# Filler products of the unit matrix in a two-block transformer kernel: TensorE's waits in four attentions and behind the last expert row

## The chip, the cores and the metric

The kernel runs on one core of a Trainium2 chip. The metric is the device time of one execution in microseconds (us). TensorE is called PE here, its weight loads PEld, VectorE DVE, ScalarE ACT, GpSimd POOL and SyncE SP, as in the profile.

## The reference: what is computed

Two transformer blocks run one after the other over 256 tokens of width 1024, all in float32.

```python
# first block
h = rmsnorm(x); proj = h @ w_in                      # convolution, q, k, v, two gates
x = x + (sigmoid(gc) * y_conv + sigmoid(ga) * y_attn) @ w_mix_out
x = x + cross_attention(rmsnorm(x), rmsnorm(mem))    # 4 heads of 256
x = x + peer_ffn(rmsnorm(x))                         # per token 128 rows of two expert tables
x = rmsnorm(x, final_g)
# second block, two layers
for l in range(2):
    proj = rmsnorm(x) @ w_in_2[l]
    main = pool_mixer(proj) if l == 0 else swa_sink_attention(q, k, v)   # 12 heads of 64
    mem_out = memory_attention(mq, mk, mv)                               # 4 heads of 64
    x = x + concat(main, mem_out) @ w_out_2[l]
    x = x + relu(rmsnorm(x) @ w_up[l]) ** 2 @ w_down[l]
```

The attention over pooled inputs of layer 0 is called "mema" in the kernel, the sliding-window attention of layer 1 "swa", and its memory attention "memb".

## The kernel before

Each engine has its own hand-written program, and semaphores tie them together. Dense weight products read float32 weights that ACT and DVE split into two rounded halves (`w_hi`, `w_lo`, lines L553 and L1407); PE multiplies them at L990 (256 tokens wide) and L1019 (512 columns wide). The small products of the attentions and the norms are plain float32.

The accumulation memory has eight banks. Four (`lin`) take the dense products in turn, four (`misc`) take everything else in turn, in the order of a list that `plan()` writes: whoever fills bank j again must wait until the use before it has been emptied. `fill_misc(key)` is that wait on PE, `misc_emptied` the same wait asked for by name, `lin_bank_free` the one for a `lin` bank.

`attention` on PE works head by head, two heads ahead with the scores. In round i it does the scores of head i+2 (s, L1101), an optional other piece of work (`fill`), the output product of head i-1 (`o`, L1114), and four or three transposes of head i's probabilities (T, L1137). T waits for `p_ready`, the normalised probabilities from DVE (L1563); `o` waits until ACT has copied the transposes out of their bank (L641). ACT does the exponentials (L628); the last of a head empties that head's score bank. DVE does the maxima (L1512, L1515), the normalisation, and takes a head's output out (L1582, L1583).

In mema the `misc` banks are shared with the pooling products (L1315): T of head 1 uses the bank that the scores of head 3 used just before. In swa, T of head i uses the bank of the output of head i-2.

The last expert row ends at L1268. Then DVE adds the sum to `x` (L1806), multiplies by the gain (L1864, which signals the point `xg`), the root of the norm is made, DVE builds a diagonal matrix of it (L1874, semaphore `root_ready`), and PE turns the block into features by eight products (`turn_block`, L1254). ACT and DVE split the result (L836, L1850) for the first dense product of the second block (L990). PE stands at `point(pe, "xg")` and then at `root_ready` meanwhile.

Of the kernel before, what the change touches and what calls it, by code (L numbers as in the profile page):

```python
# [16 lines left out]
P = 128  # L17
# [166 lines left out]
def build(nc, x_in, mem_in, mem2_in, wstream, experts, vecs_in, bc_in, final_g, rel_in, keys_in, pool_in,  # L184
# [3 lines left out]
    with ctx:  # L188
# [200 lines left out]
        def lin_bank(key):  # L389
            return banks[LIN[key] % 4]  # L390
# [22 lines left out]
        def misc_emptied(eng, key):  # L413
            eng.wait_ge(misc_free[MISC[key] % 4], MISC[key] // 4 + 1)
# [51 lines left out]
        def point(eng, name):  # L466
            eng.wait_ge(ready, POINTS.index(name) + 1)
# [472 lines left out]
        def _(pe):  # L940
            state = {"half": 0, "misc": 0}

            def fill_misc(key):

                assert MISC_ORDER[key] == state["misc"], key
                state["misc"] += 1
                j = MISC[key]
                if j >= 4:
                    pe.wait_ge(misc_free[j % 4], j // 4)
                return misc_bank(key)  # L950
# [6 lines left out]
            def half_chunk(by_feature, src, hi_made=None, lo_made=None, first=True, last=True, between=None):  # L957

                n = state["half"]
                state["half"] += 1
                name = CHUNKS[n // 2]
                i = CHUNKS[:n // 2].count(name)
                key = (name, 2 * (i % 2 if name.startswith("down") else i) + n % 2)
                if first:
                    lin_bank_free(key)
                hi, lo = w_hi[:, n % HI, :, :], w_lo[:, n % LO, :, :]  # L970
                pe.wait_ge(hi_ready, n + 1)
                for r in range(2):
                    if r and between:
                        between()
                    for turn, (w, a) in enumerate(((hi, op_hi), (lo, op_hi), (hi, op_lo))):
                        if r == 0 and turn == 1:
                            pe.wait_ge(lo_ready, n + 1)
                        for kc in range(KC):

                            if r == 0 and turn == 0 and hi_made:  # L980
                                hi_made(kc)
                            if r == 0 and turn == 2 and lo_made:
                                lo_made(kc)
                            part_, tokens_ = slice(r * P, (r + 1) * P), slice(r * HW, (r + 1) * HW)

                            start = turn == 0 and kc == 0 and first and (r == 0 or last)
                            stop = turn == 2 and kc == KC - 1 and last
                            l, m = (w[:, kc, part_], a[:, src, kc, :]) if by_feature \
                                else (a[:, src, kc, part_], w[:, kc, :])
                            mm = pe.matmul(lin_bank(key)[:, tokens_], l, m, start=start, stop=stop,  # L990
                                           skip_group_check=not (first and last))
                mm.then_inc(half_done, 1)
# [98 lines left out]

                return dict(hi_made=made(norm_hi), lo_made=made(norm_lo))

            def attention(kind, items, group, lag, scores, values, fill=()):
                def s(u):
                    b = fill_misc(("S", kind, u))
                    for qb in range(TB):
                        pairs = scores(u, qb)
                        for n, (l, r) in enumerate(pairs):
                            seen = seen_keys(kind, qb)  # L1100
                            mm = pe.matmul(b[:, qb * S:qb * S + seen], l, r[:, 0:seen], start=(n == 0),  # L1101
                                           stop=(n == len(pairs) - 1))
                    mm.then_inc(misc_full, 1)

                def first_query(kb):
                    return kb if seen_keys(kind, 0) == P else 0

                def o(i):
                    misc_emptied(pe, ("T", kind, i))
                    b = fill_misc(("O", kind, i))  # L1110
                    for e, part_ in enumerate(values(i)):
                        for kb in range(2):
                            q0 = first_query(kb) * P
                            mm = pe.matmul(b[:, e * S + q0:(e + 1) * S], part_(kb),  # L1114
                                           prob_t[:, (ITEM0[kind] + i) % 2, kb * S:(kb + 1) * S - q0],
                                           start=(kb == 0), stop=(kb == 1))
                    mm.then_inc(misc_full, 1)

                for i in range(min(lag, items)):
                    for g in range(group):  # L1120
                        s(i * group + g)
                for i in range(items):
                    if i + lag < items:
                        for g in range(group):
                            s((i + lag) * group + g)
                    if i < len(fill) and fill[i]:
                        fill[i]()
                    if i:
                        o(i - 1)
                    r = (UNIT0[kind] + i * group) % 4  # L1130
                    pe.wait_ge(p_ready, TB * (ITEM0[kind] + i + 1))
                    b = fill_misc(("T", kind, i))

                    for kb in range(2):
                        for qb in range(first_query(kb), TB):
                            at = kb * S + (qb - first_query(kb)) * P
                            mm = pe.transpose(b[:, at:at + P], prob[:, r, qb, kb * P:(kb + 1) * P], ident)  # L1137
                    mm.then_inc(misc_full, 1)
                o(items - 1)
# [59 lines left out]
            for j in range(4):  # L1199
# [4 lines left out]
                      lambda h, qb: [(q_cross[:, 2 * h + e, qb * P:(qb + 1) * P], k_cross[:, 2 * h + e, :])  # L1204
                                     for e in range(2)],
                      lambda h: [lambda kb, e=e: v_cross[:, kb, (2 * h + e) * P:(2 * h + e + 1) * P]
                                 for e in range(2)])
            for h in range(CROSS_HEADS):
                misc_emptied(pe, ("O", "cross", h))
            product_and_norm(0, "co", "ffn")  # L1210
# [80 lines left out]

            pe.wait_ge(early_lo, 1)
            point(pe, "xg")
            pe.wait_ge(root_ready, TB * ROOTED.index("mixa") + 2)
            for mm in turn_block(1, x_gained):
                mm.then_inc(misc_full, 1)
# [22 lines left out]
            def two_pools():  # L1319
# [5 lines left out]
            attention("mema", MEM_HEADS, 1, 2,  # L1325
                      lambda h, qb: [(mq_half[:, h % 2, h // 2, qb * P:(qb + 1) * P], memk[:, 0, h // 2, :])],
                      lambda h: [lambda kb: memv[:, 0, kb, (h // 2) * P:(h // 2 + 1) * P]],
                      [lambda: half_chunk(True, 0), two_pools, lambda: pool_block(0, 2)])
            for j in range(3):
                pool_block(1, j)  # L1330
            for h in range(MEM_HEADS):
# [28 lines left out]
            def swa_scores(u, qb):  # L1360

                if qb == 0 and u % 4 == 0:
# [3 lines left out]

            attention("swa", SWA_HEADS, 1, 2,
                      swa_scores,
                      lambda u: [lambda kb: v_swa[:, kb, (u // 6) * P:(u // 6 + 1) * P]])
            point(pe, "q3")  # L1370
            attention("memb", MEM_HEADS, 1, 2,
                      lambda h, qb: [(q_swa[:, h % 2, SWA_TILES + h // 2, qb * P:(qb + 1) * P],
                                      memk[:, 1, h // 2, :])],
                      lambda h: [lambda kb: memv[:, 1, kb, (h // 2) * P:(h // 2 + 1) * P]])
            for u in range(SWA_HEADS):
                misc_emptied(pe, ("O", "swa", u))
            for h in range(MEM_HEADS):
# [734 lines left out]
```

## Time and profile before

| | |
|---|---|
| median of 3 runs | 1768.34 us (1768.28 to 1770.21) |
| profiled execution, its own time | 1769.53 us |
| its span | 1767.7 us |
| PE busy | 1528.3 us (86%) |
| DVE busy | 1088.9 us (62%) |
| ACT busy | 744.8 us (42%) |
| mean granted clock of PE | 0.979 of full |

The granted clock has two values in the trace: 1.00 (2.4 GHz) and 0.50 (1.2 GHz). PE busy counts pipelined matmuls, so it is no measure of how full the array is. The span lies 1.8 us under the execution's own time.

### The profile page before, as it was taken

To read this page: it belongs to the slowest core of one execution; us is meant where nothing else is said; L and a number is where in the kernel's file an instruction comes from. 1 tells how busy PE (TensorE), PEld (TensorE's weight loads), DVE (VectorE), ACT (ScalarE), POOL (GpSimd) and SP (SyncE) were. 2 spreads that over 40 slices of the span, in tenths; PEclk is the share of its full clock that TensorE was granted. 3 is DMA by queue.
4 is the path that set the end of the run, shared out by engine and by line. 5 is a ranking of instruction groups with operands and counts; after the bars stand their busy time and mean duration, and the time that the engine had idled before them with its cause. 6 is when DMAs were issued, how large, how long until landed. Compare 5 with 4: busy or idle time off the path is not lost.

```text
span 1767.7 us, 20782 instructions
## 1 busy us (share of the span) xinstructions
PE 1528.3 (86%) x7978; PEld 1146.3 (65%) x7978; DVE 1088.9 (62%) x1959; ACT 744.8 (42%) x1386; POOL 253.0 (14%) x273
## 2 busy tenths in 40 slices
PE   7999999998997777777777777787999998789999
PEld 7998989987883322222222232265899887679987
DVE  5468646764586666667676765457544568744454
ACT  5544555343453333433333333243454355445532
POOL 0000000000024333333333343300000000000000
PEclk9999999999999999999999999998999999899999
DMA  6744444453389999999999999932455644024563
GB/s 246 248 173 143 145 142 159 170 172 96 145 319 420 422 421 422 421 421 421 421 414 422 417 414 422 420 127 67 147 179 182 194 168 143 1 77 185 191 191 119
DMA packets 71042, 442.10 MB, mean 250 GB/s; under 512 B 7031, under 2 KB 9343, under 8 KB 25504
## 3 DMA queue, kind: packets, MB, share of 16 engines
q0 software_dynamic: 36864, 268.45, 36.7%
q1 hardware_dynamic: 30208, 163.59, 26.8%
q10 hardware_dynamic: 3872, 8.75, 1.4%
q8 instruction: 63, 1.03, 0.2%
q14 instruction: 35, 0.29, 0.0%
HBM read 439.70 MB, written 2.63 MB: 250 GB/s over the span
## 4 chain that ended last, share of the span: by engine, by line
PE 57%; DMA 24%; DVE 11%; ACT 5%; issue 3%; POOL 0%; ACTq 0%; SPq 0%; DVEq 0%; POOLq 0%
PE banks L990 27%; DMA arena<-experts,xn 24%; PE banks L1019 16%; PE banks L1268 7%; DVE w_lo L1407 2%; DVE arena L1798 2%; PE banks L1114 1%; PE banks L1101 1%; PE banks L1056 1%; ACT xn L823 1%; DVE arena L1994 1%; ACT xn L827 1%; ACT op_hi L578 1%; ACT xn L816 1%; ACT w_hi L553 1%
## 5 line engine op out<-in xcount | busy, mean ns | idle before, releaser
L1268 PE MATMUL banks<-arena,xn 128*128 128x512 f32 x1024 | 481.0, 615 | 160.0 <-ACT xn L827 160.0
L1407 DVE TENSOR_TENSOR w_lo<-raw,w_hi 128x2048 fp32r<-128x2048 f32 x154 | 352.2, 2289 | 263.7 <-PE banks L990 130.1
L1268 PEld LDWEIGHTS banks<-arena,xn 128*128 128x128 f32 x1024 | 188.3, 193 | 450.6 <-ACT xn L827 257.7
L1798 DVE CUSTOM_DVE_ANT_0 arena<-arena,banks 128x1024 f32<-128x1024 f32 x256 | 312.1, 1219 | 213.6 <-DMA arena<-experts,xn 213.2
L553 ACT ACTIVATE w_hi<-raw 128x2048 fp32r<-128x2048 f32 x154 | 293.3, 1911 | 159.4 <-PE banks L1019 131.6
L526 POOL DMA_INDIRECT arena<-experts,xn x256 | 244.9, 957 | 434.2 <-PE banks L1268 382.2
L990 PE MATMUL banks<-op_hi,w_hi 128*128 128x256 f32 x1520 | 221.5, 287 | 2.3 <-ACT op_hi L578 2.3
L990 PE MATMUL banks<-op_hi,w_lo 128*128 128x256 f32 x1520 | 214.3, 284 | 9.2 <-DVE w_lo L1407 9.2
L990 PE MATMUL banks<-op_lo,w_hi 128*128 128x256 f32 x1520 | 214.1, 284 | 0.0
L816 ACT ACTIVATE xn<-xn,stat 128x2 f32<-128x2 f32 x128 | 37.8, 295 | 395.0 <-DVE xn L1798 391.9
L990 PEld LDWEIGHTS banks<-op_hi,w_hi 128*128 128x128 f32 x1520 | 198.6, 193 | 8.4 <-ACT op_hi L578 4.3
L990 PEld LDWEIGHTS banks<-op_hi,w_lo 128*128 128x128 f32 x1520 | 195.8, 192 | 11.0 <-DVE w_lo L1407 11.0
L990 PEld LDWEIGHTS banks<-op_lo,w_hi 128*128 128x128 f32 x1520 | 196.9, 193 | 0.0
L513 POOL TENSOR_TENSOR stat<-stat,small 128x2 f32<-128x2 f32 (+1 forms) x12 | 7.8, 650 | 902.0 <-DVE stat L1425 879.6
L1019 PE MATMUL banks<-w_hi,op_hi 128*128 128x512 f32 x448 | 122.5, 396 | 6.5 <-DVE op_lo L1583 3.1
L1019 PE MATMUL banks<-w_lo,op_hi 128*128 128x512 f32 x448 | 121.5, 394 | 0.0
L1019 PE MATMUL banks<-w_hi,op_lo 128*128 128x512 f32 x448 | 121.5, 393 | 0.0
L1019 PEld LDWEIGHTS banks<-w_hi,op_hi 128*128 128x128 f32 x448 | 84.4, 191 | 25.2 <-issue 8.2
L1019 PEld LDWEIGHTS banks<-w_hi,op_lo 128*128 128x128 f32 x448 | 85.4, 191 | 18.0
L1019 PEld LDWEIGHTS banks<-w_lo,op_hi 128*128 128x128 f32 x448 | 85.0, 190 | 17.9
L827 ACT ACTIVATE xn<-consts,xn 128x128 f32<-128x128 f32 x256 | 88.7, 394 | 4.2
L823 ACT ACTIVATE xn<-xn 128x1 f32<-128x1 f32 x256 | 61.4, 286 | 4.2
(224 smaller groups left out, 1149.3 us busy)
## 6 DMA issues: line engine op xcount, KB each, us to landing
raw<-wstream SPq DMA_DIRECT2D x154, 1024.0 KB, 5.3
arena<-experts,xn POOLq DMA_INDIRECT x256, 13.3
xn<-mem_in ACTq DMA_DIRECT2D x2, 1024.0 KB, 4.9
scratch<-scratch ACTq DMA_DIRECT2D x1, 1536.0 KB
x<-x_in SPq DMA_DIRECT2D x2, 512.0 KB, 4.5
arena<-scratch ACTq DMA_DIRECT2D x1, 1024.0 KB, 7.2
arena<-keys_in ACTq DMA_DIRECT2D x1, 1024.0 KB, 5.5
out_dram<-x SPq DMA_DIRECT2D x4, 256.0 KB, 2.0
```

Source lines behind the costliest of these rows:

```text
L526: pool.indirect_dma_start(rows[:, k % GSLOTS, :], None, experts, bass.IndirectOffsetOnAxis(ap=expert[:, k // PAIRS, at:at + 1], axis=0))\
L553: act.activation(w_hi[:, n % HI, :, :], raw[:, n % RAW, :, :], ACT.Copy).then_inc(hi_ready, 1)
L578: e = act.activation(op_hi[:, buf, t, :], misc_bank(("xT", n, j))[:, f * S:(f + 1) * S], ACT.Copy, scale=gain(gain_)[:, t:t + 1])
L816: act.activation(gact[:, s:s + 2], dots[:, s:s + 2], ACT.Gelu, scale=stats("ffn")[3][:, k // PAIRS:k // PAIRS + 1]).then_inc(gelu_ready, 1)
L823: act.activation(wact[:, s + e:s + e + 1], gact[:, s + e:s + e + 1], ACT.Copy, scale=weight[:, k // PAIRS, at:at + 1]).then_inc(wact_ready, 1)
L827: act.activation(diag[:, s + e, :], ident, ACT.Copy, scale=wact[:, s + e:s + e + 1])\
L990: mm = pe.matmul(lin_bank(key)[:, tokens_], l, m, start=start, stop=stop, skip_group_check=not (first and last))
L1019: mm = pe.matmul(lin_bank(key), a[:, src, k0 + kc, tb * P:(tb + 1) * P], w[:, :, kc, :], start=start, stop=stop, skip_group_check=True)
L1056: mm = pe.matmul(b[:, f * S + tb * P:f * S + (tb + 1) * P], src[:, tb, at:at + P], root_diag[:, tb, :], start=True, stop=True, skip_group_ ...
L1268: mm = pe.matmul(sums[:, n, :], diag[:, s, :], rows[:, s, D + n * CW:D + (n + 1) * CW], start=(at == 0), stop=(at == PAIRS - 1), skip_grou ...
L1407: dve.tensor_tensor(w_lo[:, n % LO, :, :], raw[:, n % RAW, :, :], w_hi[:, n % HI, :, :].bitcast(F32), ALU.subtract).then_inc(lo_ready, 1)
L1798: dve.tensor_tensor_reduce(u, u, token_rows[k // PAIRS][:, :, :], 1.0, 0.0, ALU.mult, ALU.add, dots[:, s:s + 1]).then_inc(dot_ready, 1)
```

## The change

A helper `keep_clock(b, n)` issues n float32 products of the 128 by 128 unit matrix with itself into the first 128 columns of bank b, where the real work that follows overwrites them. It is called at three kinds of places: in each `o` (3 products in cross, mema, swa and memb), ahead of T in chosen rounds (cross 3; mema 28 and 9; swa 5, 13 and 16; memb 4), and 22 times between `xg` and the turn of the last block. Since the filler writes the bank, the wait for the bank now stands ahead of the filler, and the other wait of the same step behind it.

```diff
+            def keep_clock(b, n):
+
+                for _ in range(n):
+                    pe.matmul(b[:, 0:P], ident, ident, start=True, stop=True, skip_group_check=True)
+
+            def attention(kind, items, group, lag, scores, values, fill=(), spare=None, spare_out=0):
+                spare = spare or {}
...
                 def o(i):
+                    b = fill_misc(("O", kind, i))
+                    keep_clock(b, spare_out)
                     misc_emptied(pe, ("T", kind, i))
-                    b = fill_misc(("O", kind, i))
...
                     r = (UNIT0[kind] + i * group) % 4
+                    b = fill_misc(("T", kind, i))
+                    keep_clock(b, spare.get(i, 0))
                     pe.wait_ge(p_ready, TB * (ITEM0[kind] + i + 1))
-                    b = fill_misc(("T", kind, i))
...
-                                 for e in range(2)])
+                                 for e in range(2)], spare={0: 3}, spare_out=3)
...
             point(pe, "xg")
+            lin_bank_free(("ina", 0))
+            keep_clock(lin_bank(("ina", 0)), 22)
             pe.wait_ge(root_ready, TB * ROOTED.index("mixa") + 2)
...
-                      [lambda: half_chunk(True, 0), two_pools, lambda: pool_block(0, 2)])
+                      [lambda: half_chunk(True, 0), two_pools, lambda: pool_block(0, 2)], {1: 28, 2: 9}, 3)
...
+                      spare={0: 5, 1: 13, 3: 16}, spare_out=3)
...
+                      spare={0: 4}, spare_out=3)
```

PE's instructions behind the last expert row, before the change. L1268 is the last row's product, L1254 the turn, L990 the first dense product.

```order
L1268 MATMUL banks1<-arena,xn 128x512 [waits diag_ready]
L1268 MATMUL banks1<-arena,xn 128x512
L1254 MATMUL banks2<-arena 128x128 [waits root_ready,ready,early_lo]
L1254 MATMUL banks2<-arena 128x128 x3
L1254 MATMUL banks3<-arena 128x128 x4
```

The same place after the change, where the turn has become line L1262 and the filler is L1097.

```order
L1276 MATMUL banks1<-arena,xn 128x512 [waits diag_ready]
L1276 MATMUL banks1<-arena,xn 128x512
L1097 MATMUL banks0<-consts 128x128 [waits lin_free0,ready,early_lo]
L1097 MATMUL banks0<-consts 128x128 x21
L1262 MATMUL banks2<-arena 128x128 [waits root_ready]
L1262 MATMUL banks2<-arena 128x128 x3
L1262 MATMUL banks3<-arena 128x128 x4
```

The 22 products stand behind the wait for `ready` (the point `xg`) and ahead of the wait for `root_ready`.

PE's instructions in mema before the change, from the output product of head 0 to the transposes of head 2. `misc_free1` is the semaphore of the bank that T of head 1 shares with the scores of head 3.

```order
L1114 MATMUL banks2<-arena,memv 128x256 [waits misc_free0]
L1114 MATMUL banks2<-arena,memv 128x256
L1137 MATMUL banks2<-consts,arena 128x128 [waits misc_free1,p_ready]
L1137 MATMUL banks2<-consts,arena 128x128 x3
L1315 MATMUL banks3<-arena 128x256 [waits misc_free2]
L1315 MATMUL banks3<-arena 128x256
L1114 MATMUL banks3<-arena,memv 128x256 [waits misc_free3,misc_free1]
L1114 MATMUL banks3<-arena,memv 128x256
L1137 MATMUL banks2<-consts,arena 128x128 [waits misc_free0,p_ready]
```

The same stretch after the change (L1122 is `o`, L1145 is T, L1325 the pooling product).

```order
L1122 MATMUL banks2<-arena,memv 128x256 [waits misc_free0]
L1122 MATMUL banks2<-arena,memv 128x256
L1097 MATMUL banks2<-consts 128x128 [waits misc_free1]
L1097 MATMUL banks2<-consts 128x128 x27
L1145 MATMUL banks2<-consts,arena 128x128 [waits p_ready]
L1145 MATMUL banks2<-consts,arena 128x128 x3
L1325 MATMUL banks3<-arena 128x256 [waits misc_free2]
L1325 MATMUL banks3<-arena 128x256
L1097 MATMUL banks3<-consts 128x128 [waits misc_free3]
L1097 MATMUL banks3<-consts 128x128 x2
L1122 MATMUL banks3<-arena,memv 128x256 [waits misc_free1]
```

The wait for the bank, `misc_free1`, moved from T to the first of the 28 products.

PE's instructions in swa after the change, from the output product of head 2 to the scores of head 6 (L1108). Before, the transposes L1137 waited for `misc_free0` and `p_ready` at once and nothing stood between them and the output product.

```order
L1122 MATMUL banks3<-arena 128x256 [waits misc_free1]
L1122 MATMUL banks3<-arena 128x128
L1097 MATMUL banks2<-consts 128x128 [waits misc_free0]
L1097 MATMUL banks2<-consts 128x128 x15
L1145 MATMUL banks2<-consts,arena 128x128 [waits p_ready]
L1145 MATMUL banks2<-consts,arena 128x128 x2
L1108 MATMUL banks2<-arena 128x128 [waits misc_free1]
L1108 MATMUL banks2<-arena 128x128
L1108 MATMUL banks2<-arena 128x256 x2
L1097 MATMUL banks3<-consts 128x128 [waits misc_free2]
L1097 MATMUL banks3<-consts 128x128 x2
```

The 16 products wait for the bank that DVE empties when it has taken the output of head 1.

## Rows read from the trace of the kernel before

**Rows 1.** The page, part 4: the chain that ended last, by engine.

```profile
PE 57%; DMA 24%; DVE 11%; ACT 5%; issue 3%; POOL 0%; ACTq 0%; SPq 0%; DVEq 0%; POOLq 0%
```

**Rows 2.** Windows behind the last row: stretch, length, busy (instructions) per engine, clock, DMA.

```profile
1167.60:1170.80 3.20, 0.04 (x1) 0.00 (x0) 2.58 (x4) 1.62 (x3) 0.36 (x1) 1.00 0.00 0
1170.80:1177.60 6.80, 4.52 (x21) 4.55 (x22) 3.38 (x12) 3.28 (x11) 0.74 (x2) 0.50 0.66 251
```

**Rows 3.** Timeline there: start, length, instruction, and in brackets idle time with releaser.

```profile
1166.62 1.02 PE L1268 MATMUL banks<-arena,xn 128*128 128x512 f32 x2
1169.07 1.23 DVE L1864 TENSOR_TENSOR arena<-x,arena 128x1024 f32<-128x1024 f32 x1
...
1173.08 3.75 PE L1254 MATMUL banks<-arena 128*128 128x128 f32 x16 [5.44 <-DVE arena L1874]
1174.31 0.62 ACT L836 ACTIVATE op_hi<-banks,vecs 128x128 fp32r<-128x128 f32 x2 [2.83 <-PE banks L1254]
...
1176.48 1.70 PE L990 MATMUL banks<-op_hi,w_hi 128*128 128x256 f32 x8
```

**Rows 4.** Timeline of PE at 496 us: four float32 products, 128 columns wide.

```profile
496.63 1.06 PE L1214 MATMUL banks<-arena 128*128 128x128 f32 x8
```

**Rows 5.** Windows in mema, columns as in rows 2.

```profile
1211.70:1217.10 5.40, 0.00 (x0) 0.00 (x0) 3.96 (x12) 1.09 (x5) 0.00 (x0) 0.50 0.64 193
1217.10:1222.00 4.90, 4.58 (x12) 3.24 (x12) 4.23 (x13) 1.73 (x4) 0.00 (x0) 0.50 0.00 0
...
1225.40:1232.20 6.80, 6.11 (x17) 4.62 (x16) 2.89 (x7) 0.60 (x1) 0.00 (x0) 0.50 0.01 4
```

**Rows 6.** Timeline in mema.

```profile
1209.09 1.10 PE L1114 MATMUL banks<-arena,memv 128*128 128x256 f32 x4 [0.83 <-ACT arena L641]
...
1216.47 0.46 ACT L628 ACTIVATE arena<-banks,nmax 128x256 f32<-128x256 f32 x1
...
1217.17 1.09 PE L1137 MATMUL banks<-consts,arena 128*128 128x128 f32 x4 [6.98 <-ACT arena L628]
...
1223.72 0.66 PE L1137 MATMUL banks<-consts,arena 128*128 128x128 f32 x4 [1.98 <-DVE arena L1563]
...
1230.27 4.16 PE L1315 MATMUL banks<-arena 128*128 128x256 f32 x14
```

**Rows 7.** Windows behind cross, in swa and behind memb, columns as in rows 2.

```profile
436.90:440.30 3.40, 3.40 (x10) 2.63 (x9) 0.00 (x0) 0.00 (x0) 0.00 (x0) 0.50 0.00 0
...
1501.90:1508.70 6.80, 5.43 (x20) 4.89 (x21) 5.31 (x18) 2.44 (x10) 0.00 (x0) 0.50 0.00 1
...
1510.70:1514.50 3.80, 0.00 (x1) 0.00 (x0) 3.53 (x10) 0.00 (x0) 0.00 (x0) 1.00 0.00 0
...
1536.00:1542.80 6.80, 5.99 (x17) 4.79 (x18) 3.13 (x10) 0.66 (x2) 0.00 (x0) 0.50 0.01 2
...
1556.50:1559.90 3.40, 3.38 (x8) 2.75 (x9) 0.00 (x0) 0.00 (x0) 0.00 (x0) 0.50 0.00 0
```

**Rows 8.** Timeline in swa.

```profile
1506.84 0.62 DVE L1512 TENSOR_REDUCE nmax<-banks 128x1 f32<-128x128 f32 x2 [1.21 <-PE banks L1101]
...
1513.04 0.43 DVE L1583 TENSOR_TENSOR op_lo<-banks,op_hi 64x256 fp32r<-64x256 f32 x1
...
1514.50 0.55 PE L1137 MATMUL banks<-consts,arena 128*128 128x128 f32 x3 [3.80 <-DVE arena L1563]
...
1517.13 1.65 PE L1114 MATMUL banks<-arena 128*128 128x256 f32 x4
...
1523.38 0.92 PE L1114 MATMUL banks<-arena 128*128 128x256 f32 x4 [0.52 <-ACT arena L641]
...
1525.79 0.92 PE L1114 MATMUL banks<-arena 128*128 128x256 f32 x4
...
1531.30 0.92 PE L1114 MATMUL banks<-arena 128*128 128x256 f32 x4
...
1534.40 0.92 PE L1114 MATMUL banks<-arena 128*128 128x256 f32 x4 [1.85 <-ACT arena L641]
```

More of the change, by code:

```diff
@@ L1092, in normed @@
                 return dict(hi_made=made(norm_hi), lo_made=made(norm_lo))
-            def attention(kind, items, group, lag, scores, values, fill=()):
+            def keep_clock(b, n):
[3 more added lines that the diff above has]
+                spare = spare or {}
                 def s(u):
@@ L1368, in _ @@
                       swa_scores,
-                      lambda u: [lambda kb: v_swa[:, kb, (u // 6) * P:(u // 6 + 1) * P]])
+                      lambda u: [lambda kb: v_swa[:, kb, (u // 6) * P:(u // 6 + 1) * P]],
+                      spare={0: 5, 1: 13, 3: 16}, spare_out=3)
             point(pe, "q3")
@@ L1373, in _ @@
                                       memk[:, 1, h // 2, :])],
-                      lambda h: [lambda kb: memv[:, 1, kb, (h // 2) * P:(h // 2 + 1) * P]])
+                      lambda h: [lambda kb: memv[:, 1, kb, (h // 2) * P:(h // 2 + 1) * P]],
+                      spare={0: 4}, spare_out=3)
             for u in range(SWA_HEADS):
```

## The prediction, made before the changed kernel ran

> **What bounds the kernel now.** I read the page's chain of work that ended last first: PE carries 57% of it, and all of the second block's dense products hang on PE in order [rows 1]. So what delays PE behind the last row or in an attention moves the end by as much, unless another engine was later. Then I read windows of the granted clock. It stands at 0.50 (1.2 GHz) for 6.8 us behind the last row [rows 2], from 1211.7 to 1222.0 and again from 1225.4 to 1232.2 in mema [rows 5], for 6.8 us early in swa, 6.8 us from swa's end into memb, and for 3.4 us behind cross and behind memb [rows 7]. Each time PE had stood idle just before: 5.44 us behind the last row [rows 3], 6.98 us in mema [rows 6]. In swa PE idled 3.80 us with the clock still at 1.00 [rows 7, 8], so not every wait is answered at once. Last I read the timeline at the waits for what each one ends on, since a product put ahead of a wait is free only if the engine could have been busy in it.
>
> **The price of one filler.** In the order of instructions the turn of a block is 1+3+4 = 8 products; the trace has 16 records for it [rows 3]. A plain float32 product is two records, so is a filler. At full clock eight records take 1.06 us [rows 4] and three, transposes of the same width, 0.55 after a wait [rows 8]. Five more cost 0.51, so 0.10 each by the difference and 0.13 by 1.06/8, which counts the last one's tail; I take 0.114, a filler 0.23. At half clock 16 take 3.75 us [rows 3] and four 1.09 us [rows 6], so 0.22 each, a filler 0.44. Then 22 fillers are 5.0 us (half clock 9.7), 28 are 6.4 (12.3), 16 are 3.6 (7.0), 9 are 2.0, 3 are 0.7.
>
> The Trainium skill (TensorE: Matmul & The Clock Gate, Back-to-back issue gap) gives about 81 ns for a 128-column weight load and matmul in a stream; by it a filler of two would be 0.16 us and 22 of them 3.6 us. The trace has its own duration, 0.11 a record, and that is used.
>
> **Behind the last row (A).** The fillers wait for the point xg, which comes when L1864 ends, 1169.07 + 1.23 = 1170.30, not when the last row ends at 1167.6. The turn could start at 1173.08 [rows 3]. Of PE's wait only 2.8 us lie behind xg, and 22 fillers are 5.0 us: they end at 1175.3, 2.2 us late, at full clock. The clock fell at 1170.8 [rows 2], half a microsecond after they begin; PE has then been idle 2.7 us, so I expect the fall still. The shortest stretch at half clock with PE at work is 3.4 us [rows 7]; for that long a filler costs 0.44, so 7.7 are done where full clock does 14.8, which adds 1.6 us: 3.8 us late. Given back: the turn then runs at full clock. ACT began 1.23 us after the turn (1174.31), behind four records, 0.4 us cheaper now, and L990's first eight took 1.70 us [rows 3] where four 128x256 records of twice the passes take 1.10 [rows 6]; I count 0.7 in all. A is +1.5 without a fall, +3.1 with it; at half clock throughout +6.9. I take +3.1.
>
> **mema (B).** The wait of 6.98 us before the transposes of head 1 (T1) ended on ACT L628, the exponentials of head 3, at 1216.47 + 0.46 = 1216.93 with the reading of the sum behind it [rows 6]. That is the release of T1's bank, and the change puts it ahead of the 28 fillers. They cannot run in the idle 1210.2 to 1217.1; they begin at 1217.17, where T1 began, with the clock at 0.50 [rows 5]. It was back at 1222.0: until then 4.8 us give 11 fillers, the other 17 cost 3.9, so T1 is at 1225.9, 8.7 us late. From there all at full clock: T 0.45, a pooling block 0.86 (four records of 128x256, 1.10 less the overlap [rows 6]), 3 fillers 0.7, output 0.86, 9 fillers 2.0: T2 at 1230.8 where it was at 1223.72. Two rounds of T and ACT's copy (1.35) and output (0.86) end at 1235.2, where the last pooling products began at 1230.27. Those 14 records took 4.16 us [rows 6], mostly at half clock; at 0.22 they are 3.3. They end at 1238.5 for 1234.4: B is +4.0. With the fillers at full clock throughout it is 1.7, at half throughout 7.6. DVE's part of the round hides behind PE now; before, it set T2 (1.98 us of wait).
>
> **swa and memb (C).** T1's 13 fillers (3.0 us) do fit its wait, because its bank is free early; I expect no fall at 1501.9, and DVE's wait of 1.21 us for the scores goes: -1.2. T3's 16 wait until DVE has taken head 1's output (1513.04 + 0.43 = 1513.47), 1.03 us before T3 could start: 3.6 us of filler make it 2.6 late [rows 8]. The output product of head 3 followed T3 by 2.63 us at half clock (1517.13 - 1514.50); at full clock with its 3 fillers 2.34. So it stands at -1.2 + 2.6 - 0.3 = +1.1. Then the 3 fillers of each round: output to output is 2.41 us when PE never waits (1523.38 to 1525.79), 14.17/5 = 2.83 on average up to 1531.30; with fillers PE alone needs 3.1. Five rounds add 1.3: +2.4. The wait of 1.85 us before the next output [rows 8] swallows 0.8: +1.6. The 6.8 us at half clock from 1536.0 [rows 7] held 5.99 us of PE work, 3.0 too many; some of it lay beside DVE, and I count 2.3 back: -0.7. The 3.4 us at half clock at 1556.5 are dense products on the path, 1.7 back, since no idle of PE is long enough ahead of them. C is -2.4. The uncertain piece is PE's 2.8 us of idle before T3's fillers: if the clock falls there, +1.6 and C is -0.8.
>
> **Cross.** Three fillers make T0 about 0.4 us late; DVE's waits absorb it. The half clock at 436.9 stays: no filler stands in PE's last idle before it. Zero, between -1.7 (no fall) and +0.4.
>
> **Sum.** 3.1 + 4.0 - 2.4 = +4.7 against the profiled execution's own 1769.53 us gives 1774.2; that execution lies 1.2 us over the median of the runs, so 1773.0.
>
> **Rivals.** *The forecast itself (0.52)* holds +4.7 and, with the clock falling at T3 too (0.2 of the 0.52), +6.3 and 1774.6. *No fall behind the last row or at T3 (0.25)*: 1.5 + 4.0 - 2.4 = +3.1, 1771.4. For it: 2.7 us of idle is less than any wait here that a fall answered; against: the fall came at 1170.8 with PE idle only 3.2 us. *The fillers do not lift the clock, or keep missing it (0.10)*: A 6.9 or B 7.6 in place of my values, 1776 to 1781. *Full clock through all three stages (0.05)*: A 1.5, B 1.7, C -2.4, +0.8, 1769.1. Against it stands the idle of 7 us in mema that nothing fills. The Trainium skill (the same page, Part 1) says that activity releases the throttle and idleness brings it back; by that rule alone this case would hold, and the rule agrees with the idle ahead of each half-clock stretch. *Faster (0.08)*: the fillers run inside the waits after all, from 1167.7 and 1210.2. Then A is -0.7, B about -2.5 (the outputs and pooling products from 1225.4 on at full clock), C about -4.4 with T3's fillers hidden: -7.6, 1760.7. It decides when a bank is emptied by PE's arrival; the timeline says it is not at T1, and that would have to be another semaphore's wait. It also holds in part if a filler is one record.
>
> **Numbers.** This kernel's measurement tells 0.2% (3.5 us) from no change, so 1764.8 to 1771.9 is "same". The forecast and the slow rival give slower 0.62, and the no-fall case splits, mostly same: slower 0.65, same 0.27, faster 0.08. The range 1769.5 to 1776.5 leaves out the far ends of both.
>
> **What would show it.** L1097 has about twice as many records as products, 0.11 or 0.21 apart. The turn (L1262) starts at 1175 to 1177 and no longer waits for root_ready. In mema the first of 56 records starts at 1217 plus the shift, behind L628, and T2 has no wait. T3 in swa starts 3.6 us after L1583's end, and output to output is 3.1. The half clock at the seam of swa and memb and behind memb is gone. I am wrong if the fillers of mema start right behind the output of head 0, if a filler is one record, or if the clock at T1 is back much sooner or later than 4.8 us after they begin.

## The result: 0.3% slower, and the profile after

| | before | after |
|---|---|---|
| median | 1769.86 us (1768.28 to 1772.24, 8 runs) | 1775.82 us (1773.38 to 1776.63, 8 runs) |
| profiled execution, its own time | 1769.53 us | 1775.92 us |
| its span | 1767.7 us | 1774.1 us |
| mean granted clock of PE | 0.979 | 0.990 |

The ratio is 1.0031, with a 95% interval of 1.002 to 1.0042. The clock rose, as a filler is there to make it, and the time rose with it. The page of the changed kernel gives its span, PE's busy time, and the shares of the chain that ended last, by engine:

```profile
span 1774.1 us, 21439 instructions
PE 1551.6 (87%) x8322; PEld 1178.9 (66%) x8322; DVE 1089.6 (61%) x1959; ACT 744.7 (42%) x1386; POOL 253.0 (14%) x273
PE 58%; DMA 24%; DVE 10%; ACT 4%; issue 3%; POOL 0%; ACTq 0%; SPq 0%; DVEq 0%; PEldq 0%; POOLq 0%
```

PE has 23.3 us more of busy time, in a span that is 6.4 us longer. Where those 6.4 us lie is read from the lengths of seven stages, taken in both traces between the same instructions:

| stage, from, to | before | after | difference |
|---|---|---|---|
| upstream: start, end of the last row's products | 1167.64 | 1168.07 | +0.4 |
| A: end of the last row, third pass of the first dense product | 11.34 | 11.92 | +0.6 |
| between: third pass, first score of mema | 16.21 | 16.21 | 0.0 |
| B: first score of mema, 13th product L1019 of "outa" | 43.45 | 48.18 | +4.7 |
| dense: to the first score of swa | 252.94 | 254.59 | +1.7 |
| C: first score of swa, 13th product L1019 of "outb" | 69.34 | 68.35 | -1.0 |
| tail, to the end | 206.80 | 206.79 | 0.0 |

Of the differences, only B's is larger than what a stage moves by between traces that leave it as it was (under "The order of the waits without fillers").

**Behind the last row.** PE's timeline of the changed kernel: start, length, engine, line, operation, records, and in brackets the idle time before and what ended it. It answers to [rows 3].

```profile
1164.37 3.70 PE L1276 MATMUL banks<-arena,xn 128*128 128x512 f32 x8 [1.19 <-ACT xn L827]
1170.83 5.15 PE L1097 MATMUL banks<-consts 128*128 128x128 f32 x44 [2.76 <-issue]
1175.82 1.95 PE L1262 MATMUL banks<-arena 128*128 128x128 f32 x16
1177.52 1.67 PE L990 MATMUL banks<-op_hi,w_hi 128*128 128x256 f32 x8
1179.99 1.12 PE L990 MATMUL banks<-op_lo,w_hi 128*128 128x256 f32 x8
```

DVE's product with the gain, which signals xg:

```profile
1169.50 1.23 DVE L1876 TENSOR_TENSOR arena<-x,arena 128x1024 f32<-128x1024 f32 x1
```

The 22 products are 44 records, 0.117 us each. They begin 0.1 us behind xg (1169.50 + 1.23 = 1170.73), and PE idles 2.76 us ahead of them. The turn has no wait left: it starts when the last filler is done, 7.75 us after the row's end where it was 5.44, so 2.3 late. In return it runs at full clock. Before, the third pass of the first dense product stood here, 5.89 us behind the turn of [rows 3]:

```profile
1178.97 1.12 PE L990 MATMUL banks<-op_lo,w_hi 128*128 128x256 f32 x8
```

That is 1178.97 - 1173.08, and after it is 1179.99 - 1175.82 = 4.17: 1.7 us are given back. All of it lies in the turn itself: L990 follows its start by 1.70 us (1177.52 - 1175.82) and did by 3.40 (1176.48 - 1173.08). L990's first eight records take 1.67 us now and took 1.70.

**mema.** The same view, where [rows 6] stood before:

```profile
1210.03 0.94 PE L1097 MATMUL banks<-consts 128*128 128x128 f32 x6 [0.68 <-ACT arena L641]
1210.80 1.03 PE L1122 MATMUL banks<-arena,memv 128*128 128x256 f32 x4
1218.11 9.16 PE L1097 MATMUL banks<-consts 128*128 128x128 f32 x56 [6.28 <-ACT arena L628]
1227.11 0.60 PE L1145 MATMUL banks<-consts,arena 128*128 128x128 f32 x4
1229.95 2.17 PE L1097 MATMUL banks<-consts 128*128 128x128 f32 x18
1231.96 0.60 PE L1145 MATMUL banks<-consts,arena 128*128 128x128 f32 x4
1236.47 3.19 PE L1325 MATMUL banks<-arena 128*128 128x256 f32 x14
1241.54 1.16 PE L1019 MATMUL banks<-w_hi,op_hi 128*128 128x512 f32 x4 [1.89 <-DVE op_lo L1922]
```

ACT's timeline at the end of that idle:

```profile
1217.51 0.47 ACT L628 ACTIVATE arena<-banks,nmax 128x256 f32<-128x256 f32 x1
```

PE still idles 6.28 us, from 1211.8 to 1218.1, with nothing in it, because the wait for the bank stands ahead of the fillers and ends on head 3's exponentials. The 56 records begin then, and T1 comes 9.0 us after their start. The last pooling products take 3.19 us where they took 4.16 [rows 6]. Behind them PE waits 1.89 us for DVE ahead of "outa"; before, it waited 1.39:

```profile
1235.81 1.16 PE L1019 MATMUL banks<-w_hi,op_hi 128*128 128x512 f32 x4 [1.39 <-DVE op_lo L1910]
```

**swa.** PE from head 0's output product on (fillers of T1, T1 itself, then those of T3, T3, and two of the later outputs), where [rows 8] stood:

```profile
1507.29 3.07 PE L1097 MATMUL banks<-consts 128*128 128x128 f32 x26
1510.67 0.55 PE L1145 MATMUL banks<-consts,arena 128*128 128x128 f32 x3 [0.32 <-DVE arena L1575]
1519.62 5.47 PE L1097 MATMUL banks<-consts 128*128 128x128 f32 x32 [2.32 <-DVE op_lo L1595]
1524.92 0.49 PE L1145 MATMUL banks<-consts,arena 128*128 128x128 f32 x3
1527.23 0.82 PE L1122 MATMUL banks<-arena 128*128 128x256 f32 x4
1530.19 0.82 PE L1122 MATMUL banks<-arena 128*128 128x256 f32 x4
```

T1's fillers do fit their wait, which was 3.22 us before and is 0.32 now:

```profile
1503.27 0.90 PE L1137 MATMUL banks<-consts,arena 128*128 128x128 f32 x3 [3.22 <-DVE arena L1563]
```

T3's begin only when DVE has taken head 1's output, and T3 comes 5.3 us after their start. Six outputs then follow each other every 2.96 us.

**The clock.** Stretches of the changed kernel, from and to: length, PE busy and its records, granted clock, share and rate of the DMA; these answer to [rows 2, 5, 7].

```profile
1171.00:1175.80 4.80, 4.80 (x44) 1.00 0.81 295
1175.80:1185.00 9.20, 9.18 (x76) 1.00 0.08 33
1218.00:1223.70 5.70, 5.59 (x26) 0.50 0.00 0
1223.70:1238.00 14.30, 14.27 (x104) 1.00 0.01 2
1520.70:1524.10 3.40, 3.40 (x18) 0.50 0.00 0
1524.10:1545.00 20.90, 20.27 (x146) 1.00 0.01 1
1445.00:1455.80 10.80, 7.62 (x41) 0.84 0.38 127
```

Behind the last row the clock stays at 1.00. In mema it is 0.50 from 1216.9 until 1223.7, 5.6 us after the fillers begin. In swa it falls 1.1 us after T3's fillers have begun and is back 3.4 us later. The last line is a fall in the dense part, at the mixb norm (the norm ahead of layer 1), where the change adds nothing and where the trace of before has none: from 1452.4, for 3.4 us, 1.7 us of time.

### The profile page after: what moved, and what is told of

It reads as the page before. It is cut to its first block, busy times and chain, and to the rows that moved or that the text cites. A ratio compares the mean times of both kernels' runs of the same rounds, so it can differ in the third digit from the quotient of the medians.

```text
span 1774.1 us, 21439 instructions
## 1 busy us (share of the span) xinstructions
PE 1551.6 (87%) x8322; PEld 1178.9 (66%) x8322; DVE 1089.6 (61%) x1959; ACT 744.7 (42%) x1386; POOL 253.0 (14%) x273
## 4 chain that ended last, share of the span: by engine, by line
PE 58%; DMA 24%; DVE 10%; ACT 4%; issue 3%; POOL 0%; ACTq 0%; SPq 0%; DVEq 0%; PEldq 0%; POOLq 0%
PE banks L990 27%; DMA arena<-experts,xn 24%; PE banks L1019 16%; PE banks L1276 7%; DVE w_lo L1419 2%; DVE arena L1810 2%; PE banks L1097 2%; PE banks L1122 1%; PE banks L1108 1%; PE banks L1056 1%; ACT xn L823 1%; DVE arena L2006 1%; ACT xn L827 1%; ACT op_hi L578 1%; ACT xn L816 1%
## 5 line engine op out<-in xcount | busy, mean ns | idle before, releaser
L990 PE MATMUL banks<-op_hi,w_lo 128*128 128x256 f32 x1520 | 215.0, 284 | 9.2 <-DVE w_lo L1419 9.2
L990 PE MATMUL banks<-op_hi,w_hi 128*128 128x256 f32 x1520 | 220.8, 287 | 2.3 <-ACT op_hi L578 2.3
L990 PE MATMUL banks<-op_lo,w_hi 128*128 128x256 f32 x1520 | 213.9, 283 | 0.0
L990 PEld LDWEIGHTS banks<-op_hi,w_lo 128*128 128x128 f32 x1520 | 196.6, 192 | 11.0 <-DVE w_lo L1419 11.0
L990 PEld LDWEIGHTS banks<-op_hi,w_hi 128*128 128x128 f32 x1520 | 197.4, 192 | 8.8 <-ACT op_hi L578 4.3
L990 PEld LDWEIGHTS banks<-op_lo,w_hi 128*128 128x128 f32 x1520 | 196.7, 193 | 0.0
L1019 PE MATMUL banks<-w_hi,op_hi 128*128 128x512 f32 x448 | 121.8, 394 | 7.1 <-DVE op_lo L1595 3.1
L1019 PE MATMUL banks<-w_lo,op_hi 128*128 128x512 f32 x448 | 120.6, 391 | 0.0
L1019 PE MATMUL banks<-w_hi,op_lo 128*128 128x512 f32 x448 | 120.2, 390 | 0.0
L1019 PEld LDWEIGHTS banks<-w_hi,op_hi 128*128 128x128 f32 x448 | 83.6, 189 | 25.6 <-issue 9.0
L1019 PEld LDWEIGHTS banks<-w_lo,op_hi 128*128 128x128 f32 x448 | 84.7, 189 | 17.8
L1019 PEld LDWEIGHTS banks<-w_hi,op_lo 128*128 128x128 f32 x448 | 84.5, 189 | 17.8
## 6 DMA issues: line engine op xcount, KB each, us to landing
scratch<-scratch ACTq DMA_DIRECT2D x1, 1536.0 KB
```

What stands on the lines that cost most here:

```text
L1019: mm = pe.matmul(lin_bank(key), a[:, src, k0 + kc, tb * P:(tb + 1) * P], w[:, :, kc, :], start=start, stop=stop, skip_group_check=True)
```

## The experiments

All stages below are lengths in the profiled execution, A, B and C as in the table above. Gains and losses in us are the ratio less one, times 1770.

### One part alone

Each kernel keeps the order of waits of the changed kernel and the fillers of one part.

```diff
 last_only:  keep_clock(lin_bank(("ina", 0)), 22) only
 mema_only:  {1: 28, 2: 9}, 3 only
 swa_only:   swa spare={0: 5, 1: 13, 3: 16}, spare_out=3, memb spare={0: 4}, spare_out=3 only
```

last_only: 

> Only the 22 fillers behind the last row. Theory of late fillers (they begin at the point xg, 2.8 us before the turn could start, and are 5.0 us long): the turn starts 7.5 to 8.2 us after the last row's end instead of 5.4, and the first dense product's third pass 0.5 to 1.5 us later than before, since the clock is back at 2.4 GHz; +0.5 to +1.5 us in all, within what timing can tell. Rival (the fillers are pure delay, nothing is given back): +2.3 us. Rival (they hold the clock and lie in the wait): -0.7 us.

mema_only: 

> Only the fillers of mema (28, 9, and 3 in each output). Theory of the bank wait: the 28 begin right after the exponentials of head 3, T1 starts about 9 us after them, and the stage from its first score product to the first product of outa is 4 to 5 us longer than before: +4 to +5 us in all, most of the whole change's +5.5. Rival (the rounds of swa carry the loss): mema alone is within 1 us of before.

swa_only: 

> Only the fillers of swa and memb. Theory: the loss at T3 and in the rounds (output to output 2.96 to 3.1 us for 2.8 on average) is outweighed by the half-clock stretches that go: from swa's first score product to the first product of outb 0 to 2.5 us shorter than before. Rival (3 fillers a round on a PE that is nearly full are the main cost): 1 to 3 us longer.

| | ratio, 95% | in us | its stage in the trace, before |
|---|---|---|---|
| last_only | 1.0019 (1.0008 to 1.003) | +3.4 | A 11.91, 11.34 |
| mema_only | 1.003 (1.0018 to 1.0042) | +5.3 | B 48.14, 43.45 |
| swa_only | 0.9986 (0.9978 to 0.9995) | -2.5 | C 68.22, 69.34 |

The three add up to +6.2 us, and all together, with cross, measured +5.5 (3.5 to 7.4). So no interaction of the parts shows beyond the uncertainty, mema loses the most, and swa with memb gains. For last_only trace and times differ. Its profiled execution took 1767.81 us at a mean clock of 0.984 and shows no half clock behind the row; its part up to the last row is also 2.2 us shorter than in the trace of before. The other eleven took 1771.81 to 1777.99 at 0.977 to 0.981. A fall behind the row in those could be part of the reason, but not all: a mean clock lower by 0.003 to 0.007 is 11 to 25 us more at half clock, more than the 6.8 us of the longest stretch seen behind the row. Those executions have no trace, so where the 3.4 us lie is not shown.

### The order of the waits without fillers

```diff
 order_only: all fillers out, fill_misc still ahead of misc_emptied and of p_ready
```

> The change with no filler at all: only the waits of the output product and of the transposes stand in the new order (bank first, then data). Theory (the order of two waits ahead of one instruction changes nothing): the stages of mema and swa as in before (43.5 and 69.3 us), ratio 1.000 within 0.001. Rival (a wait of its own on PE's queue costs time at each step): each of the 28 output products and 28 transposes some tens of ns later, 1 us or more in all.

Ratio 0.9998 (0.9989 to 1.0008), so between -1.9 and +1.4 us. The order of two waits ahead of one instruction costs nothing that the runs can tell; the rival's 1 us is not excluded. The trace has B at 44.40 and C at 68.46, with a single half clock of 20.5 us from 1211.4.

This trace and the others show how far a single trace can be trusted, its grain. A stage whose instructions a kernel leaves as they were, apart from the order of these waits, measured

- up to the last row (ten traces without cross's fillers): 1165.2 to 1169.7 us,
- A (eight): 11.30 to 12.05 us,
- B (six): 43.45 to 44.87 us,
- dense (thirteen): 252.9 to 253.0 us, or 254.3 to 254.6 with a fall at the mixb norm,
- C (eight): 67.76 to 70.63 us.

So the +0.6 of A and the -1.0 of C in the table of the changed kernel say nothing by themselves, and neither does swa_only's C of 68.22; for these two parts the times must tell. B's 48.1 with 28 fillers behind the wait lies far outside.

### The same fillers inside the waits

A filler that goes into a bank of the dense products needs no `misc` bank, so it can stand ahead of both waits. `keep(n)` does that: "outa", "outb" or "co" is the projection that follows, whose bank is free by then.

```diff
+                def keep(n):
+                    if n:
+                        lin_bank_free(idle)
+                        keep_clock(lin_bank(idle), n)
...
                 def o(i):
-                    b = fill_misc(("O", kind, i))
-                    keep_clock(b, spare_out)
+                    keep(spare_out)
                     misc_emptied(pe, ("T", kind, i))
+                    b = fill_misc(("O", kind, i))
...
-                    b = fill_misc(("T", kind, i))
-                    keep_clock(b, spare.get(i, 0))
+                    keep(spare.get(i, 0))
                     pe.wait_ge(p_ready, TB * (ITEM0[kind] + i + 1))
+                    b = fill_misc(("T", kind, i))
```

mema_lin does it in mema, with no other fillers: 

> mema's fillers alone, the same 28, 9 and 3, but written into a bank of the dense products that is free, so the waits of T and of the outputs stand where they stood before. Theory of the bank wait: the 28 begin right behind the output of head 0 and end inside the wait of 7 us, T1 starts where it did, and the stage is 1.5 to 2.5 us shorter than before, since the clock no longer falls. Rival (it is the fillers' number that costs, wherever they wait): 2 to 4 us longer than before, as with mema_only.

Ratio 0.9972 (0.9959 to 0.9985), so -5.0 us where mema_only has +5.3 with the same 28, 9 and 3 products. PE in mema_lin:

```profile
1208.21 6.41 PE L1097 MATMUL banks<-consts 128*128 128x128 f32 x56
1215.36 0.63 PE L1150 MATMUL banks<-consts,arena 128*128 128x128 f32 x4 [0.73 <-ACT arena L628]
1217.12 0.83 PE L1097 MATMUL banks<-consts 128*128 128x128 f32 x6
```

The 56 records stand right behind the output product of head 0, take 6.41 us instead of 9.16, and T1 still waits 0.73 us for ACT and starts 22.0 us behind the first score, as before: they cost nothing. B is 41.05, and no half clock is in it. The stage is 2.4 us shorter than before, at the upper end of what was expected; the times give 5.0 (2.7 to 7.3), and where the rest lies is not shown.

last_early moves the 22 ahead of `point(pe, "xg")`, with no other fillers: 

> Only the 22 fillers behind the last row, ahead of the point xg instead of behind it. Theory: they run from 0.1 us behind the last row's end, 5.0 us long, the turn starts at 5.4 to 5.5 us behind the row as before, at 2.4 GHz, and the third pass of the first dense product starts 10.2 to 10.9 us behind the row's end, for 11.3 to 11.9 before: -0.5 to -1.5 us in all. Rival (ACT and DVE pace this stretch, the clock does not matter): no change in the stretch.

```profile
1168.66 5.07 PE L1097 MATMUL banks<-consts 128*128 128x128 f32 x44
1174.27 2.02 PE L1262 MATMUL banks<-arena 128*128 128x128 f32 x16 [0.53 <-DVE arena L1886]
```

The turn starts 5.45 us behind the row. A is 9.68 in the trace, 1.7 us less than before and 2.2 less than last_only; 10.2 to 10.9 was expected, since the full clock gives back 1.7 us in the turn. The ratio is 0.9989 (0.9977 to 1.0001), which does not exclude "no gain"; last_only has 1.0019 (1.0008 to 1.003). The same products are about 5 us cheaper ahead of xg by the times, of which the traces show 2.2.

### How many, and at what price

```diff
 mema_14:    mema_only with {1: 14, 2: 9}
```

> mema_only with 14 fillers ahead of head 1's transposes where it has 28. Theory (the fillers start behind the bank's release by ACT L628, so each one is time on the path until the clock is back, and the last 14 run at full clock): 28 records of 0.11 us fewer, 3.1 us: from the first scores of mema to the 13th product of the stage's output projection about 45.1 us where mema_only has 48.1; ratio to before about 1.001. Rival (the fillers pay by lifting the clock, so fewer of them leave the half clock standing in the outputs and pooling products behind): the stage is only about 1 us shorter or not at all.

Ratio 1.0006 (0.9996 to 1.0015). B is 44.74, 3.4 us less than mema_only's 48.14: 14 products fewer are 28 records fewer, 0.12 us each. B was expected at 45.1.

```profile
1215.45 5.71 PE L1097 MATMUL banks<-consts 128*128 128x128 f32 x28 [6.29 <-ACT arena L628]
1221.00 0.60 PE L1145 MATMUL banks<-consts,arena 128*128 128x128 f32 x4
```

Mostly at half clock, the 28 records take 5.71 us, 0.20 each; the 28 that mema_only has on top ran at full clock. So the first half of the fillers gave back by lifting the clock about what it cost (B +1.3 us against the trace of before, +0.3 against order_only; the times +1.1, -0.7 to +2.7), and the second half was pure delay.

### The outputs of swa alone

```diff
 swa_out:    swa spare={}, spare_out=3, nothing else
```

> Only the 3 fillers ahead of each output of swa, nothing ahead of T and nothing in memb. Theory: output to output becomes 2.96 us in the rounds with scores, 0.1 to 0.2 more than DVE's pace of 2.76, so up to 1.5 us lost over the stage and about as much given back where the clock holds; the fall of the clock in the wait of 3.8 us ahead of T3 stays. The stage within 1 us of before. Rival (the outputs' fillers alone hold the clock in swa): no stretch at half clock in the stage, 2 us or more shorter.

Ratio 0.9999 (0.999 to 1.0008), C 69.86, inside the grain of C. Output to output is 2.96 us, and the fall ahead of T3 stays (from 1517.5, for 6.8 us), both as expected. The three products of each round bring nothing by themselves. swa_only adds the fillers ahead of T in swa and all those of memb; which of the two brings its gain is not separated, and the intervals of the two runs overlap a little.

### Everything inside the waits

all_in_wait is the whole change with `keep` in all four attentions, and the 22 ahead of xg: 

> The whole change with the same numbers of products, but all of them in a bank of the dense products that is free, so that T's and the outputs' waits stand as before the change, and the 22 ahead of the point xg. Theory of late fillers: behind the last row they end inside the wait (5.0 of 5.4 us), in mema as in the run of mema alone (-2.4 us in the stage), in swa T3's 16 fit its wait of 3.8 us; in all 4 to 7 us under before, the stage from swa's first scores to the second group of outb at or under 67 us for 69.3. Rival (the number of fillers costs): at least as slow as the change, +3 to +6 us.

in_wait_lean is the same with the products of `o` kept only in the last rounds of an attention (`keep(spare_out if i + lag + 1 >= items else 0)`): 

> As the run before it, but an output gets its 3 fillers only when no more scores are to come (the last rounds of each attention). Theory that PE alone sets the rounds of swa with 3 fillers in each: output to output falls back from 2.96 us to about 2.8, the stage is 0.5 to 1.5 us shorter than with them. Rival (they are hidden by waits, and hold the clock): the same or longer by up to 1.7 us per stretch at half clock that comes back.

all_in_wait has 1761.3 us (1760.09 to 1763.52) and a ratio of 0.9946 (0.9933 to 0.996); in_wait_lean has 0.9951 (0.9938 to 0.9965), and the two cannot be told apart by the times. In the traces in_wait_lean's C is 63.54 where all_in_wait has 64.37, 0.8 us shorter, and its outputs follow each other every 2.82 us on average instead of 2.96, as the theory has it. PE of all_in_wait behind the last row and at T3 of swa:

```profile
1167.31 5.07 PE L1097 MATMUL banks<-consts 128*128 128x128 f32 x44
1172.92 2.02 PE L1267 MATMUL banks<-arena 128*128 128x128 f32 x16 [0.53 <-DVE arena L1891]
1508.41 3.74 PE L1097 MATMUL banks<-consts 128*128 128x128 f32 x32
1512.18 0.55 PE L1150 MATMUL banks<-consts,arena 128*128 128x128 f32 x3
```

The turn starts 5.44 us behind the row, as before, and T3's 32 records take 3.74 us, at full clock and with no idle ahead. A is 9.67, B 42.61 and C 64.37, all three below every value of the list above. What is left at half clock in the second block, apart from the last microseconds, are 3.4 us at the first product of "outa" and 3.4 at the mixb norm.

### Three more places

PE's idle ahead of those two, and of the dense product behind cross, is filled too.

```diff
+            lin_bank_free(("co", 0))
+            keep_clock(lin_bank(("co", 0)), 6)
             for h in range(CROSS_HEADS):
                 misc_emptied(pe, ("O", "cross", h))
...
+            lin_bank_free(("outa", 0))
+            keep_clock(lin_bank(("outa", 0)), 6)
             for h in range(MEM_HEADS):
                 misc_emptied(pe, ("O", "mema", h))
...
+                    if j == 0 and n == "mixb":
+                        keep_clock(b, 10)
```

> Same as in_wait_lean with three more places filled: 6 fillers into a free dense bank ahead of the first dense product behind cross and ahead of the first behind mema (1.4 us each, in waits of 1.85 and 1.89 us), and 10 (2.3 us) ahead of the wait for the second block's mixb norm (3.18 us). Theory (a fall of the clock follows an idle of PE, and a filler that lies in that idle keeps it up): no half clock at those three places (436.5, 1231.8, 1443.5 in in_wait_lean, 3.4 us each), about 1.7 us back at each, where dense products are on the path: about 4 to 5 us shorter than in_wait_lean, ratio to the kernel before about 0.992 to 0.993. Rival (the fall has another cause than the idle right ahead of it, or the fillers delay the product behind them as much as they give): same as in_wait_lean within 1 us, ratio 0.995.

The mixb norm in in_wait_lean:

```profile
1442.77 5.44 PE L1056 MATMUL banks<-arena,x 128*128 128x128 f32 x32 [3.18 <-DVE arena L1463]
```

the same norm before, where the clock stayed at 1.00 behind the same idle (the view ends at 1448, in the middle of it):

```profile
1445.38 2.81 PE L1056 MATMUL banks<-arena,x 128*128 128x128 f32 x23 [3.18 <-DVE arena L1446]
```

and in three_more, with the end of mema ahead of it:

```profile
1230.95 1.50 PE L1099 MATMUL banks<-consts 128*128 128x128 f32 x12
1233.00 1.17 PE L1019 MATMUL banks<-w_hi,op_hi 128*128 128x512 f32 x4 [0.55 <-DVE op_lo L1933]
1439.26 2.39 PE L1099 MATMUL banks<-consts 128*128 128x128 f32 x20
1442.51 3.73 PE L1058 MATMUL banks<-arena,x 128*128 128x128 f32 x31 [0.86 <-DVE arena L1469]
```

The norm's products take 3.73 us instead of 5.44. B is 41.05 for 42.62, the dense part 252.90 for 254.57, and no half clock is left between 1106.9 + 3.4 and the last microseconds of the execution. That the three new fillers did this is not shown: at these three places the idle was left unfilled in thirteen, eight and thirteen other traces (behind cross 1.8 us, ahead of "outa" 1.89, at the norm 3.18), and ten, five and six of them had no fall there either. B is 41.05 in mema_lin too, and the dense part 252.94 before.

The median is 1759.94 us (1757.82 to 1761.06), the ratio 0.9937 (0.9924 to 0.9951): the lowest of all, 0.6% ahead of before and 0.9% ahead of the change. Against in_wait_lean that is 2.5 us less where 4 to 5 were expected, and the intervals of the two ratios overlap, so the rival ("the same within 1 us") stands. The profiled executions are 1.7 us apart: 3.2 less in B and the dense part, and 1.4 more up to the last row.

### Transposes as fillers

```diff
-                for _ in range(n):
-                    pe.matmul(b[:, 0:P], ident, ident, start=True, stop=True, skip_group_check=True)
+                for _ in range(2 * n):
+                    pe.transpose(b[:, 0:P], ident, ident)
```

> mema_lin (fillers of mema alone, in a free dense bank, inside the waits) with each float32 product of the unit matrix replaced by two transposes of it, the same number of records (56, 18, 6). The Trainium skill (TensorE: Matmul & The Clock Gate, Part 4) says that transposes do not count as activity: by that rule the half clock stands in mema as in the kernel before (from about 1210, 10 us) and the stage is 43 to 44.5 us, ratio near 1.000. Rival (a transpose keeps the clock up as a product does): no half clock in mema, stage 41.1 us as in mema_lin, ratio 0.997.

PE's fillers in mema_turns, and the granted clock over them:

```profile
1208.46 6.28 PE L1097 MATMUL banks<-consts 128*128 128x128 f32 x56
1208.40:1216.00 7.60, 6.73 (x62) 1.00 0.44 140
```

A transpose costs one record of 0.11 us, at full clock. In this execution B is 41.05, as with products, and no half clock is in it, where all nine traces that leave this wait empty (6.28 to 6.98 us of idle) have a fall in it. The Trainium skill (TensorE: Matmul & The Clock Gate, Part 4) says that the full clock does not engage for transposes, which do not count as busy the same way. This trace goes against that, and for this execution the measurement decides.

The times do not settle it for the others. The profiled execution (1763.94 us) and one more (1763.99) have a mean clock of 0.988; the other eight took 1767.85 to 1770.77 at 0.980 to 0.983. mema_lin had seven of nine at 1763.58 to 1765.44. The ratio is 0.9991 (0.9981 to 1.0) against 0.9972 (0.9959 to 0.9985): over the executions transposes are worse. Whether they hold the clock in some executions alone is not shown, since only the one has a trace.

## Why the prediction was right, step by step

The forecast was +4.7 us on the profiled execution; the trace has +6.4, and the medians differ by 6.0 (5.5 by the ratio). In the trace 1.7 us of this are the fall at the mixb norm, where the change adds nothing, and 0.4 lie upstream, where only cross's fillers stand. The three stages of the forecast sum to +4.3 for +4.7, and that they come so close is in part luck: A came out 2.5 us lower than forecast, B 0.7 and C 1.4 higher. By the times of the parts alone the three are nearer: +3.4 for +3.1, +5.3 for +4.0, -2.5 for -2.4.

- **A filler is two records of 0.11 us.** It is: 344 records for 172 products, 0.117 us each in the 44, about 0.21 at half clock (26 records in 5.59 us).
- **A, +3.1 with a fall.** The 2.2 us late at full clock came out as 2.3, and the fall did not come in the profiled execution. The give-back was mis-sized: 1.7 us, not 0.7. I had counted the four records that ACT waits for, and all 16 of the turn stand ahead of L990 on PE; the part that I had counted for L990's first eight is not there (1.67 us for 1.70). The trace has +0.6, within the grain of A. The times of last_only give +3.4 (1.4 to 5.3). That is near +3.1 but does not confirm it: with 1.7 given back the forecast's own sum with a fall is 3.8 - 1.7 = +2.1, and no trace shows a fall there with the fillers in place.
- **B, +4.0.** Right in its mechanism and nearly in size: +4.7. The fillers begin behind L628 as forecast, 21.9 us behind the first score, where T1 had stood at 22.0. T1 is 8.9 us later for 8.7, since the clock came back 5.6 us after they began, not 4.8. At the end of the pooling products +4.2 are left; the other 0.5 is PE's longer wait for DVE ahead of "outa", which the sum did not have. mema_lin shows the reason to be the place: with the same products inside the wait the stage is shorter than before.
- **C, -2.4, or -0.8 with a fall at T3.** The fall came, and the trace has -1.0; the times of swa_only give -2.5 (0.9 to 3.9). T1's 13 fit their wait. T3's 32 records took 5.3 us, mostly at half clock, for 3.6. Head 3's output stands 2.7 us late, as the sum with the fall has it. Output to output is 2.96 us, not 3.1, so the five rounds add 0.6 us for 1.3. The half clock at the seam and behind memb is gone, as forecast.
- **Cross, 0.** Nothing measurable. The half clock of 436.9, forecast to stay, did not come in this execution; nor did it in nine other traces with nothing changed in PE's last idle before it, so its absence cannot be put down to the change. No run has cross's fillers alone.
- **The rivals.** What came in the trace was listed by none: no fall behind the last row, but one at T3, which by the forecast's own terms is 1.5 + 4.0 - 0.8 = +4.7 as well. The reading that 2.7 us of idle is less than any wait that a fall answered was wrong for the trace of before: it has falls behind 1.85 us at 1536.0 [rows 7, 8], and behind 1.29 us at 1556.5, where the forecast saw no idle long enough. Full clock through all stages needs the idle in mema to be bridged, and the 6.28 us stand. The faster case was worked out at -7.6 us with the fillers inside the waits (A -0.7, B -2.5, C -4.4), and that is what all_in_wait builds: -9.6 (7.1 to 11.9), in its trace A -1.7, B -0.8 with a fall at "outa", C -5.0. It was nearly the right sum for another kernel.

## What to carry to other kernels

A filler keeps the clock up only if it can run in the idle it is meant for, so it must depend on nothing that ends that idle, least of all on the bank that the waiting work needs: give it a buffer that has long been free. Put ahead of the last wait and sized a little below it, it cost nothing here; behind the wait each product is delay, and past the point at which the clock is up it bought nothing. A higher mean clock is no gain in itself: here it went from 0.979 to 0.990 and the kernel became slower. And compare a stage with several traces that leave it alone, not with one: here such a stage moved by 0.8 to 2.9 us.

## What the runs showed of the hardware

- Where PE stood idle for 5.44 us (behind the last row) a fall of the clock came in eight traces of eight, and for 6.28 to 6.98 us (in mema) in nine of nine. With the fillers in that idle there was none, in four and in five traces.
- For shorter idles it came in some traces and not in others, though the instructions around were the same: 3.18 us at the mixb norm, seven of thirteen; 1.89 us ahead of "outa", three of eight; 1.8 us behind cross, three of thirteen. Behind the last row 2.76 us were answered by no fall in two traces, while in swa a fall followed 2.32 us of idle ahead of T3's fillers. So the length of the idle alone does not tell which.
- The same 56 records of the unit matrix take 6.41 us at full clock and 9.16 when they must first lift it.
